# First transfers of the sync queue: modulation weights ahead of the small front loads

## What was changed

The six small issues leave the sync queue, whose first issue is now the first chunk of `w_mod`. ScalarE's queue issues the condition vectors ahead of x, and the four small tensors behind x. Sizes, tiles, semaphores and counts stay as they are.

```diff
@@ block.sync
-            with nc.allow_non_contiguous_dma(reason="small vectors by channel"):
-                sp.dma_start(cond[:, :, 0:1].rearrange("p k s -> p (k s)"), d["c_ctx"].rearrange("(p k) -> p k", k=KC)).then_inc(S("cond_in"), 16)
-                sp.dma_start(cond[:, :, 1:2].rearrange("p k s -> p (k s)"), d["c"][0].rearrange("(p k) -> p k", k=KC)).then_inc(S("cond_in"), 16)
-            sp.dma_start(ident[:, :], d["k_ident"]).then_inc(S("front_small"), 16)
-            sp.dma_start(pick[:, :], d["k_pick"]).then_inc(S("front_small"), 16)
-            sp.dma_start(bias_rows[0:16, :], d["b_mod"][0, 0:2 * D].rearrange("(r c) -> r c", c=P)).then_inc(S("front_small"), 16)
-            sp.dma_start(bias_rows[16:24, :], d["norm1_g"][0].rearrange("(r c) -> r c", c=P)).then_inc(S("front_small"), 16)
             for j in range(len(FIRST)):
@@ block.scalar
+            with nc.allow_non_contiguous_dma(reason="small vectors by channel"):
+                act.dma_start(cond[:, :, 0:1].rearrange("p k s -> p (k s)"), d["c_ctx"].rearrange("(p k) -> p k", k=KC)).then_inc(S("cond_in"), 16)
+                act.dma_start(cond[:, :, 1:2].rearrange("p k s -> p (k s)"), d["c"][0].rearrange("(p k) -> p k", k=KC)).then_inc(S("cond_in"), 16)
             act.dma_start(X[:, 0, :], d["x_prompt"][0]).then_inc(S("x_loaded"), 16)
             act.dma_start(X[:, 1:3, :], d["x_sample"][0].rearrange("(b p) n -> p b n", p=P)).then_inc(S("x_loaded"), 16)
+            act.dma_start(ident[:, :], d["k_ident"]).then_inc(S("front_small"), 16)
+            act.dma_start(pick[:, :], d["k_pick"]).then_inc(S("front_small"), 16)
+            act.dma_start(bias_rows[0:16, :], d["b_mod"][0, 0:2 * D].rearrange("(r c) -> r c", c=P)).then_inc(S("front_small"), 16)
+            act.dma_start(bias_rows[16:24, :], d["norm1_g"][0].rearrange("(r c) -> r c", c=P)).then_inc(S("front_small"), 16)
             act.wait_ge(S("cond_in"), 32)
```

## The computation

```python
def adaln(cond, w, b):
    mod = jax.nn.silu(cond) @ w + b
    return [a[:, None, :] for a in jnp.split(mod, 6, axis=-1)]

def modulate(h, shift, scale):
    return h * (1 + scale) + shift

# context tokens: cond = c_ctx; latent tokens: cond = c
for l in range(DEPTH):
    m = adaln(c_ctx[None], w_mod[l], b_mod[l])
    h = modulate(rms_norm(xc, norm1_g[l]), m[0], m[1])
    y = mixer(h)                      # l = 0: gated linear attention | spatial gating; l = 1: attention
    xc = xc + m[2] * y
    xc = channel_sublayer(xc, m, l)   # modulated by m[3], m[4], m[5]; 32 gated-MLP experts
```

## Where the time went without the edit

| | us |
|---|---|
| median of 3 runs | 1031.92 |
| lowest, highest | 1031.05, 1036.8 |
| span of the profiled execution | 1032.2 |
| TensorE busy (matmul) | 932.1 (90%) |
| ScalarE busy | 226.4 (22%) |
| all transfers | 303.59 MB, mean 294 GB/s |
| chain that ended last | TensorE 61%, DMA 26% |

### One profiled run, no edit

The page is one execution under the profiler, slowest core; times in us unless marked ns, Lnnn a source line. Parts: engine busy times, 40 slices in busy tenths (PEclk is TensorE's granted clock), DMA queues, the critical chain, the costliest instruction groups (busy, mean ns, idle before and its releaser), DMA issues.

```text
span 1032.2 us, 11969 instructions
## 1 busy us (share of the span) xinstructions
PE 932.1 (90%) x4160; PEld 472.0 (46%) x4160; DVE 461.3 (45%) x1038; ACT 226.4 (22%) x460; POOL 105.2 (10%) x162
## 2 busy tenths in 40 slices
PE   2799999999989999999997998899799999999992
PEld 0455444645344434444443456544444454454451
DVE  1167623234524435434454274814533543534547
ACT  2223232211311112112113114411211111211212
POOL 2300011300210000000002101020001000000001
PEclk9899999899989999999998999999789999999997
DMA  9992351956889999999999373020299999999951
GB/s 304 364 354 83 105 179 54 341 194 247 333 364 420 421 420 419 421 420 420 420 383 326 93 255 133 0 88 20 104 422 418 420 420 420 421 420 419 420 238 61
DMA packets 76567, 303.59 MB, mean 294 GB/s; under 512 B 9641, under 2 KB 9953, under 8 KB 51064
## 3 DMA queue, kind: packets, MB, share of 16 engines
q1 hardware_dynamic: 67368, 282.85, 69.2%
q0 software_dynamic: 7888, 15.60, 4.6%
q10 hardware_dynamic: 1280, 4.72, 1.2%
HBM read 309.75 MB, written 5.32 MB: 305 GB/s over the span
## 4 chain that ended last, share of the span: by engine, by line
PE 61%; DMA 26%; DVE 5%; ACT 3%; issue 2%; SPq 2%; DVEq 0%; POOL 0%; POOLq 0%; ACTq 0%
DMA ring<-in_w_exp_up 23%; PE psum L707 16%; PE psum L1026 14%; PE psum L1052 4%; PE psum L779 4%; PE psum L905 4%; PE psum L731 4%; DMA ring<-in_w_mod 2%; DVE ht L1801 1%; PE psum L1000 1%; PE psum L980 1%; PE psum L953 1%; PE psum L1159 1%; PE psum L803 1%; DMA arena<-h_rows,arena 1%
## 5 line engine op out<-in xcount | busy, mean ns | idle before, releaser
L1026 PE MATMUL psum<-ring,arena 128*64 128x512 f32 x1024 | 227.2, 593 | 10.0 <-DMA ring<-in_w_exp_up 8.5
L707 PE MATMUL psum<-ring,ht 128*128 128x512 f32 (+1 forms) x432 | 170.5, 552 | 3.4 <-ACT ht L1227 2.7
L1026 PEld LDWEIGHTS psum<-ring,arena 128*64 128x64 f32 x1024 | 89.3, 137 | 144.8 <-issue 133.5
L1052 PE MATMUL psum<-ring,arena 128*64 128x512 f32 x512 | 116.9, 598 | 8.4 <-DVE ht L1801 7.0
L707 PEld LDWEIGHTS psum<-ring,ht 128*128 128x128 f32 x432 | 81.5, 191 | 85.5 <-issue 77.2
L1801 DVE TENSOR_TENSOR ht<-ht,psum 128x512 f32<-128x512 f32 x172 | 105.4, 680 | 4.0 <-PE psum L1015 2.0
L1844 DVE TENSOR_TENSOR arena<-arena,psum 128x256 f32<-128x256 f32 x32 | 13.5, 421 | 175.0 <-ACT arena L1370 175.0
L1377 ACT ACTIVATE y_top<-psum,arena 128x512 fp32r<-128x512 f32 x64 | 44.0, 687 | 182.6 <-PE psum L1052 182.6
L1832 DVE SCALAR_TENSOR_TENSOR y_low<-psum,arena,y_top 128x512 fp32r<-128x512 f32 x64 | 48.0, 751 | 79.3 <-ACT y_top L1377 79.3
L1014 PE MATMUL psum<-y_top,to_token 128*128 128x512 f32 x192 | 79.6, 414 | 3.5 <-DVE y_low L1832 3.5
L1015 PE MATMUL psum<-y_low,to_token 128*128 128x512 f32 x192 | 76.4, 398 | 0.0
(11 more groups left out here) (299 smaller groups left out, 896.5 us busy)
## 6 DMA issues: line engine op xcount, KB each, us to landing
ring<-in_w_exp_gate SPq DMA_DIRECT2D x32, 2048.0 KB, 18.1
ring<-in_w_exp_up SPq DMA_DIRECT2D x32, 2048.0 KB, 23.0
ring<-in_w_exp_down SPq DMA_DIRECT2D x32, 2048.0 KB, 20.6
ring<-in_w_mod SPq DMA_DIRECT2D x24, 2048.0 KB, 15.1
ring<-in_w_in_even SPq DMA_DIRECT2D x5, 2048.0 KB, 19.9
ring<-in_w_in_odd SPq DMA_DIRECT2D x3, 2048.0 KB, 20.0
ring<-in_w_out_even SPq DMA_DIRECT2D x2, 2048.0 KB, 8.7
shift_scale<-mod_rows POOLq DMA_DIRECT2D x2, 2048.0 KB, 10.0
```

The source lines that it names most:

```text
L707: mm = pe.matmul(psum[:, to, 0:cols], HT[:, b, k, :], w[:, k, :], start=(k == 0), stop=(k == KC - 1))
L1026: mm = pe.matmul(psum[64 * e:64 * e + 64, 2, :], XT[:, k, 64 * e:64 * e + 64], RG[:, 3 * v:3 * v + 2, e, k, :], start=(k == 0), stop=(k == ...
L1052: mm = pe.matmul(psum[64 * e:64 * e + 64, 4 + n, :], HTS[v][:, k, 64 * e:64 * e + 64], RD[:, 3 * v + 2, e, k, n * 512:(n + 1) * 512], star ...
```

## Timing with the edit

Run time stayed within half a per cent, up by 0.38%.

| | before | after |
|---|---|---|
| median, us (14 runs each) | 1032.84 | 1037.60 |
| lowest, highest, us | 1027.89, 1036.80 | 1034.34, 1041.08 |
| span of the profiled execution, us | 1032.2 | 1038.9 |
| ratio after / before | | 1.0038, 95% interval 1.0025 to 1.0052 |

The kernel became slower by 0.38%, about 3.9 us (2.6 to 5.4 by the interval); the two medians themselves lie 4.8 us apart, inside that interval. The lines of `kernel.py` shift by seven in TensorE's part: L724 after is L731 before.

What follows compares the result with a forecast made beforehand. Bound by transfers, TensorE's front waiting for the fourth modulation chunk: 1.6 us from room at 2 to 6 us, 1.3 at 8 to 10, some 0.6 after, 3.5 in all, 2.4 taken, giving 1029.5 us, range 1026.0 to 1033.0.

Steps and rivals of the forecast that it cites:

- Slack for x: Before the third chunk's products at 29.90 us: x can land several us later; some 6 us of slack absorb it.
- Gain from an earlier stream: At the front's wait for the fourth chunk: filling transfer room from 2 us gives up to 3.5 us; 2.4 taken.
- The ceiling of 7.15 us: Sync queue's first modulation chunk issued at 0.75 instead of 7.90 us: at most 1024.8 us, not expected.
- Bound by transfers, shift passed in full: TensorE's front waits 19.71 us for the fourth chunk, until 33.53; a shift there should reach the end in full.
- The other side: x and identity land so late that transposes and columns end after the fourth chunk lands: front 3 us later, 1035 us.

## Afterwards

### Why the prediction was wrong

**Main cause.** The measured outcome, 0.38% slower, comes from 2,048 packets of 4 B, the two condition vectors, that now pass beside the stream of 2 MB weight chunks and ahead of x, which waits for them in its queue. With its first chunk issued at 0.75 us, the sync queue alternates with ScalarE's queue packet for packet (1,329 against 1,332 packets from 10 to 18 us). The vectors take until 19.4 us instead of 10.9, x, which stands behind them on the same queue, until 25.4 instead of 9.5, and TensorE's products of transposed x begin 3.83 us later. With the same queues and order but the vectors in 256 runs of 32 B, x landed at 15.5 us, those products began at 40.87 us instead of 45.69, and the median was 1032.0 us instead of 1037.6. With only the two vectors put back on the sync queue, those products began at 41.44 us and the median was 1033.3 us.

**Slack for x: this step failed.** The prediction said that x could land several us later and that some 6 us of slack between the last normalization and the third chunk's products would absorb it. x landed 16 us later, and the last normalization ended 14.4 us later, at 33.82 instead of 19.39. The slack itself was larger than counted. The sum stopped at the third chunk's products and left out that TensorE then waited for the fourth chunk; it also counted all transposes, most of which can run while the normalization goes on. After the change 3.75 us passed from the last normalization to the fourth chunk's products, which began at 33.58 us before, so an estimate of the slack is 33.58 - 3.75 - 19.39, or 10.4 us. The 4.0 us by which the delay exceeds it are close to the measured 3.83. The issue count on ScalarE's queue was noticed, and also that the vectors took until 10.91 us almost without chunks beside them (x ran beside them until 9.5 us), but not what that meant: 8 KB that need 9 us are many packets, and each would now share the engines with a 2 KB packet. The destination view in the code, a column of a tile with two interleaved streams, said that every value is its own run. Worked out from the trace, a turn of both queues on one of 16 DMA engines takes 8 us x 16 / 1,332 = 96 ns; the 128 turns per engine that the vectors need are 12 us by this estimate, before x may follow. (Up to 10 us ScalarE's queue had passed only 714 packets, so the last vector landed at 19.4 us.)

The Trainium skill, page "DMA: Bandwidth & Descriptors", section "Rules for kernel authors", says that a non-contiguous last dimension turns into one descriptor per element. By that rule, the trace agrees: the kernel before has 2,488 packets under 512 B up to 20 us, and 709 with the contiguous layout. The same page of the Trainium skill, section "Queues, rings and completion order", says that each DMA engine goes round the queues that have work for it, a packet at a time, where a packet is typically a group of some 9 to 17 descriptors. The equal counts here agree with taking turns; how large the groups are, the counts of this profile don't show.

**Gain from an earlier stream: mis-sized.** The prediction took 2.4 us for the earlier landing of the fourth chunk, from room for 0.61 MB at 2 to 6 us and more after 8 us. It landed 0.8 us earlier, at 32.7 instead of 33.53 us. The room at 8 to 10 us was filled (337 instead of 131 GB/s), but 2 to 6 us gave only 0.15 MB more (217 GB/s from 2 to 4 us, less than before), 6 to 8 us carried 287 GB/s instead of 360, and from 10 to 18 us, beside the 4 B packets, 0.09 MB less passed. Up to 18 us the net was 0.36 MB less 0.09 MB, or 0.27 MB, worth 0.7 us at 388 GB/s. The four chunks landed at 11.4, 17.4, 27.5 and 32.7 us, against 17.3, 22.7, 28.1 and 33.5 before: a head start of 5.9 us had shrunk to 0.8 once x's bytes had passed too. The ceiling of 7.15 us was rightly set aside. With the vectors in 32 B runs in both kernels, the changed order gains nothing that can be seen: 1032.0 us against 1031.6 with the old order, and the products of transposed x at 40.87 against 40.42.

**Bound by transfers, shift passed in full: right.** The prediction said that TensorE leaves the front (its work before the products of transposed x) only when the last transfer for it has landed, and that a shift there reaches the end. The front moved by 3.83 us, the first expert transfer of the chain by 3.75, and the time by 3.9. But the transfer that bound the front was no longer the fourth chunk. The prediction took it that the old last arrival would stay the last, and so counted an earlier chunk as an earlier end.

**The other side.** It was named as it happened (x so late that transposes end after the fourth chunk's landing; front 3 us later; 1035 us) and was close in size: 3.83 us and 1037.6. The error was a range that ended at 1033.0, below it, with no number for x's landing beside chunks. The chances do not show this: 0.04 stood for slower by over 0.5%, and both 1035 us and the measured 0.38% belong to the 0.86 for within 0.5%.

### What to carry to other kernels

Before a transfer is moved beside a bulk stream, count its packets and not its bytes: look at both views for the longest contiguous run. A load of many tiny packets belongs ahead of the bulk on every queue (here, with the first chunk 2.1 us later, the vectors landed at 5.3 instead of 19.4 us), and nothing that is needed soon should stand behind it in its own queue; better still, lay out the tile so that the packets disappear. Where DMA engines are busy anyway, an earlier issue of the largest load gains little, so ask first which arrival becomes the last one once the order changes.

### What the runs showed of the hardware

- A packet of 4 B costs little by itself. The two vectors landed 3.0 and 3.8 us after their issues with nothing large beside them, 9.4 us each beside x, and 12.6 and 17.9 us beside 2 KB packets of the chunks. So most of such a wait is the neighbour's packet.
- Issuing also stalls. The issue of x's first part took 0.39 us before and 7.34 us after, and the engine that issues can do nothing else meanwhile: ScalarE reached its first table load at 14.15 us instead of 1.71. With the vectors in 32 B runs the same issue took 0.50 us, and that table load came at 6.36 us. The late first chunk that the change was to cure had the same origin: in the kernel before, the sync queue sat 4.30 us in the issue of the identity, right behind the two vectors. With 32 B runs in the kernel before it took 0.43 us, and the first chunk was issued at 3.77 instead of 7.90 us, with no issue moved. The issue of the identity in the timeline of the kernel before:

```profile
2.16 4.30 SPq L430 DMA_DIRECT2D ident<-in_k_ident  x1
```

- How early the first chunk is issued hardly mattered. Between an issue at 0.75 and one at 7.90 us, the fourth chunk's landing moved by 0.8 us. The Trainium skill, page "DMA: Bandwidth & Descriptors", section "Rules for kernel authors", holds that spreading DMAs over the queues of several engines brings no bandwidth, since all share the same 16 DMA engines. The trace agrees within 3%: from 18 to 24 us the kernel before moved 387 GB/s over the sync queue alone, and the kernel after 397 GB/s over both.
